# Second layer of a two-layer encoder: score banks, ring slots, and the order of attention work and weight rounding

**Profiler page.** The page is one execution under the profiler, slowest core; times in us unless marked ns, Lnnn a source line. Parts: engine busy times, 40 slices in busy tenths (PEclk is TensorE's granted clock), DMA queues, the critical chain, the costliest instruction groups (busy, mean ns, idle before and its releaser), DMA issues. The chain is left out here.

```text
span 974.0 us, 14362 instructions; the slowest of 8 cores (960.6 to 974.0 us)
## 1 busy us (share of the span) xinstructions
PE 882.0 (91%) x5610; PEld 808.3 (83%) x5610; DVE 606.2 (62%) x871; ACT 533.3 (55%) x1097; POOL 292.6 (30%) x384
## 2 busy tenths in 40 slices
PE   4999959988898999999999999976999987887887
PEld 3999949978788899999899999866999865776665
DVE  4444269657684355556565555554778488989866
ACT  5565465545354555555555555534455476766744
POOL 0001040184955433333234333200112143624300
PEclk9899968999899999999999999977888999999989
DMA  8784256655460100001000000006776598778886
GB/s 255 209 278 151 76 189 182 189 162 150 141 195 2 45 22 23 23 24 43 22 23 23 23 23 22 23 22 214 225 232 202 155 319 264 227 254 264 261 254 218
DMA packets 41618, 137.06 MB, mean 141 GB/s; under 512 B 7888, under 2 KB 8336, under 8 KB 39760
## 3 DMA queue, kind: packets, MB, share of 16 engines
q1 hardware_dynamic: 41552, 136.16, 44.9%
HBM read 135.09 MB, written 1.05 MB: 140 GB/s over the span
## 5 line engine op out<-in xcount | busy, mean ns | idle before, releaser
L129 DVE TENSOR_TENSOR sl_second_w_lo<-ring,sl_second_w_hi 128x1024 fp32r<-128x1024 f32 x136 | 177.4, 1317 | 66.8 <-ACT sl_second_w_hi L122 65.4
L122 ACT ACTIVATE sl_second_w_hi<-ring 128x1024 fp32r<-128x1024 f32 x136 | 142.2, 1057 | 89.6 <-DMA ring<-in_second_blocks 87.8
L141 PE MATMUL la_kv<-kv_w_hi,c_hi 128*128 128x256 f32 x512 | 149.5, 292 | 0.0
L143 PE MATMUL la_kv<-kv_w_hi,c_lo 128*128 128x256 f32 x512 | 144.9, 283 | 0.0
L142 PE MATMUL la_kv<-kv_w_lo,c_hi 128*128 128x256 f32 x512 | 144.8, 283 | 0.0
L151 PE MATMUL q_banks<-q_x_both,q_query_w_hi 128*128 128x384 f32 x320 | 105.9, 399 | 15.0 <-DVE q_query_w_lo L129 8.6
L142 PEld LDWEIGHTS la_kv<-kv_w_lo,c_hi 128*128 128x128 f32 x512 | 97.9, 191 | 0.0
L143 PEld LDWEIGHTS la_kv<-kv_w_hi,c_lo 128*128 128x128 f32 x512 | 97.9, 191 | 0.0
L141 PEld LDWEIGHTS la_kv<-kv_w_hi,c_hi 128*128 128x128 f32 x512 | 97.7, 191 | 0.1
L141 PE MATMUL kl_banks<-kl_latent_w_hi,kl_x_hi 128*128 128x288 f32 x256 | 79.0, 308 | 14.7 <-DVE kl_latent_w_lo L439 13.1
L151 PE MATMUL sl_banks<-qn,sl_second_w_hi 128*128 128x384 f32 x256 | 83.7, 398 | 9.3 <-DVE sl_second_w_lo L129 9.3
(11 more groups left out here) (254 smaller groups left out, 2271.5 us busy)
## 6 DMA issues: line engine op xcount, KB each, us to landing
ring<-in_second_blocks SPq DMA_DIRECT2D x136, 512.0 KB, 5.1
ring<-in_gate_blocks SPq DMA_DIRECT2D x40, 512.0 KB, 4.6
ring<-in_x_rows SPq DMA_DIRECT2D x8, 1024.0 KB, 6.0
kv_w_raw<-in_ukv_blocks SPq DMA_DIRECT2D x16, 512.0 KB, 3.7
x_place<-in_x_tiles SPq DMA_DIRECT2D x6, 1024.0 KB, 6.7
ring<-in_uq_blocks SPq DMA_DIRECT2D x16, 384.0 KB, 3.2
kl_raw<-in_latent_blocks SPq DMA_DIRECT2D x8, 576.0 KB, 11.6
x_place<-in_x_tiles SPq DMA_DIRECT2D x8, 256.0 KB, 12.0
```

The source lines that it names most:

```text
L122: self.nc.scalar.activation(hi, raw, ACT.Copy).then_inc(self.hi_made, 1)
L129: self.nc.vector.tensor_tensor(lo, raw, hi.bitcast(F32), ALU.subtract).then_inc(self.lo_made, 1)
L141: nc.tensor.matmul(to, a_hi, b_hi, start=clear, stop=False, skip_group_check=True)
L143: return nc.tensor.matmul(to, a_lo, b_hi, start=False, stop=last, skip_group_check=True)
```

**Starting point.**

| what | before |
|---|---|
| time, median of 3 (lowest to highest) | 973.59 us (972.68 to 981.04) |
| profiled execution, its own time | 977.17 us |
| profiled execution, span of its slowest core (core 1) | 974.0 us |
| spans of the eight cores | 960.6 to 974.0 us |
| busy share of the span: TensorE, VectorE, ScalarE, GpSimd | 91%, 62%, 55%, 30% |
| 775 to 910 us (queries, gates, attention): TensorE, VectorE, ScalarE, GpSimd busy | 113.49, 116.51, 95.85, 56.73 us of 135 |
| the same stretch: granted clock, DMA busy share, rate | 0.97, 0.79, 260 GB/s |
| 910 to 970 us (output slabs): TensorE, VectorE, ScalarE, GpSimd busy | 51.54, 44.33, 32.63, 6.94 us of 60 |
| the same stretch: granted clock, DMA busy share, rate | 0.94, 0.80, 256 GB/s |
| DMA of second-layer blocks: 136 of 512 KB, median from issue to landing | 5.1 us |

**Reference program.**

```python
x2 = x + (o_first * silu(gate_first)) @ w_o_first          # end of layer one
k, v = split(rmsnorm(x2, kv_g) @ w_kv);  k = rmsnorm(k)     # 4 shared key heads of 64
q, gate = split(rmsnorm(x2, b_g) @ b_w_in)                  # 2048 columns each, 32 heads of 64
q = rmsnorm(q, per head)
s = q @ k.T / 8 + bias                                      # window of 128 keys per chunk of 64 queries
p = softmax([s, sink])[..., :-1]
out = x2 + ((p @ v) * silu(gate)) @ b_w_o
```

**Change tried.** The ring of the second layer gets ten slots for raw blocks and for `lo`, and six for `hi`. Scores and transposed probabilities get two PSUM banks each. From the first query slab on, ScalarE and VectorE do the steps hung on block n before they prepare block n+4. The softmax works in place in `probs`, and `biased` is gone. GpSimd keeps only the small root of the row norms in that phase: ScalarE squares the rows and rounds the gated output, VectorE scales rows and probabilities, lowers the sinks and makes the output's `lo`.

```diff
 class WeightStream:
+        self.hi_depth = hi_depth or depth
-        self.hi = sb(f"{self.name}_hi", [P, self.depth, size], F32R)
+        self.hi = sb(f"{self.name}_hi", [P, self.hi_depth, size], F32R)
     def round(self, act, n):
         act.wait_ge(self.loaded[n % self.depth], 16 * (n // self.depth + 1))
+        if self.hi_depth < self.depth and n >= self.hi_depth:
+            act.wait_ge(self.used, n - self.hi_depth + 1)
...
-        self.ws = WeightStream(nc, "second_w", keep["ring"], blocks, 7, early=2)
+        self.ws = WeightStream(nc, "second_w", keep["long_ring"], blocks, 10, early=2, hi_depth=6)
...
-            TURN, SCORE, PROBS, OUT = 4, 5, 6, 7
+            TURN, OUT = 4, 7
+            SCORE, PROBS = (5, 1), (6, 3)
...
+            at(start_of(Q_SLAB) + 2, "rows_norm", 0)
+                at(queries_end[g] + 2, "rows_norm", g + 1)
...
 GpSimd, per step: the bodies of these leave it
-                            norm_keys()
+                            root(0)
-                            norm_queries(m)
-                        elif what == "score":
-                            lower_sinks(m)
-                        elif what == "invert":
-                            norm_probs(m)
-                        elif what == "o_split":
-                            split_output(m)
+                            root(m + 1)
...
 TensorE
                 def score(u):
-                    if u >= 1:
-                        pe.wait_ge(s_biased, u)
+                    if u >= 2:
+                        pe.wait_ge(s_biased, u - 1)
-                        to = banks[:, SCORE, m * P:(m + 1) * P]
+                        to = banks[:, SCORE[j], m * P:(m + 1) * P]
                 def turn_probs(u):
-                    if u >= 1:
-                        pe.wait_ge(p_split, u)
+                    if u >= 2:
+                        pe.wait_ge(p_split, u - 1)
...
 ScalarE
+                        nc.scalar.activation(row_squares[:, :, :], rows[:, :, 0:SWKV * SWD], ACT.Square).then_inc(rows_squared, 1)
+                        nc.scalar.activation(flat(row_squares[:, :, :]), rows[:, i % 2, :], ACT.Square).then_inc(rows_squared, 1)
+                def round_output(g):
+                    nc.scalar.activation(o_hi[:, g * PAIRS:(g + 1) * PAIRS, 0:OWN], o_gated[:, :, :], ACT.Copy).then_inc(o_hi_made, 1)
...
-                    ws.round(act, n + AHEAD)
+                    if s < Q_SLAB:
+                        ws.round(act, n + AHEAD)
                     if k + PER_BLOCK == KD:
                         take(s, kind, i)
                     for what, m in beside.get(n, ()):
...
+                    if s >= Q_SLAB:
+                        ws.round(act, n + AHEAD)
...
 VectorE
+                def norm_rows(m):
+                    dve.wait_ge(rows_ready, m + 1)
+                        heads = rows[:, (m - 1) % 2, :].rearrange("p (h c) -> p h c", h=GROUP)
+                        nc.vector.tensor_tensor(heads, heads, along(r_rows[:, :], SWD), ALU.mult).then_inc(rows_normed, 1)
...
-                    nc.vector.tensor_tensor(flat(biased[b][:, :, :]), banks[:, SCORE, :], flat(bias[:, b, :, :]), ALU.add)\
+                    nc.vector.tensor_tensor(flat(probs[b][:, :, :]), banks[:, SCORE[b], :], flat(bias[:, b, :, :]), ALU.add)\
+                    nc.vector.tensor_tensor(sink_prob[b][:, :], neg_max[b][:, :], sinks, ALU.subtract).then_inc(lowered, 1)
...
+                    p = probs[b][:, :, :]
+                    nc.vector.tensor_tensor(p, p, along(inverse[b][:, :], P), ALU.mult).then_inc(p_normed, 1)
...
+                def rest_output(g):
+                    nc.vector.tensor_tensor(o_lo[:, heads, 0:OWN], o_gated[:, :, :], o_hi[:, heads, 0:OWN].bitcast(F32),
+                                            ALU.subtract).then_inc(o_split, 1)
...
-                    ws.rest(dve, n + AHEAD)
+                    if s < Q_SLAB:
+                        ws.rest(dve, n + AHEAD)
...
+                    if s >= Q_SLAB:
+                        ws.rest(dve, n + AHEAD)
```

More of the change, by code:

```diff
@@ L74, with __init__ @@
 class WeightStream:
-    def __init__(self, nc, name, ring, blocks, depth, early=0):
+    def __init__(self, nc, name, ring, blocks, depth, early=0, hi_depth=None):
         self.nc, self.name, self.raw, self.blocks, self.depth, self.early = nc, name, ring, blocks, depth, early
+        self.hi_depth = hi_depth or depth
         self.loaded = [nc.alloc_semaphore(f"{name}_loaded{r}") for r in range(depth)]
@@ L113, in slot @@
     def slot(self, n):
-        return (x[:, n % self.depth, 0:self.size(n)] for x in (self.raw, self.hi, self.lo))
+        return (x[:, n % depth, 0:self.size(n)] for x, depth in ((self.raw, self.depth), (self.hi, self.hi_depth), (self.lo, self.depth)))
     def round(self, act, n):
@@ L133, in part @@
         cols = self.blocks[n].shape[2]
-        return (x[:, n % self.depth, k * cols + a:k * cols + b] for x in (self.hi, self.lo))
+        return (x[:, n % depth, k * cols + a:k * cols + b] for x, depth in ((self.hi, self.hi_depth), (self.lo, self.depth)))
 def three_passes(nc, to, left, right, first, last, clear=None):
@@ L1352, in build @@
             neg_sink = sb("neg_sink", [P, SWH // 2])
-            bias = sb("bias", [P, 2, PAIRS, P])
             rows = sb("rows", [P, 2, BANK])
@@ L1365, in build @@
                 hk_hi, hk_lo = (place.enter_context(nc.sbuf_tensor(f"sl_{n}", [P, KD, LIVE], F32R)) for n in ("hk_hi", "hk_lo"))
+            bias = sb("bias", [P, 2, PAIRS, P])
             gate_rows, gate_tanh = sb("gate_rows", [P, BANK]), sb("gate_tanh", [P, BANK])
-            biased, probs, o_t = ([sb(f"{n}{b}", [P, PAIRS, P]) for b in range(2)] for n in ("biased", "probs", "o_t"))
+            probs, o_t = ([sb(f"{n}{b}", [P, PAIRS, P]) for b in range(2)] for n in ("probs", "o_t"))
             pt_hi, pt_lo = ([sb(f"{n}{b}", [P, PAIRS, P], F32R) for b in range(2)] for n in ("pt_hi", "pt_lo"))
@@ L1470, in _ @@
                                 sp.wait_ge(s_biased, u - 1)
+                            else:
+                                sp.wait_ge(ws.used, end_of(KV_SLAB))
                             sp.dma_start(bias[:, u % 2, :, :], io["window_bias"][:, u % 2, u // 2 * PAIRS:(u // 2 + 1) * PAIRS, :])\
@@ L1501, in root @@
                     nc.gpsimd.tensor_tensor(r_rows[:, :], r_rows[:, :], power[:, :], ALU.pow).then_inc(rows_ready, 1)
[L1503 to L1541, removed]
                 pool.wait_ge(consts_made, 4)
@@ L1597, in turn_probs @@
                     pe.wait_ge(p_normed, u + 1)
-                    if u >= 1:
-                        pe.wait_ge(p_split, u)
+                    if u >= 2:
+                        pe.wait_ge(p_split, u - 1)
                     for m in range(PAIRS):
-                        last = nc.tensor.transpose(banks[:, PROBS, m * P:(m + 1) * P], probs[u % 2][:, m, :], ident[:, :])
+                        last = nc.tensor.transpose(banks[:, PROBS[u % 2], m * P:(m + 1) * P], probs[u % 2][:, m, :], ident[:, :])
                     last.then_inc(p_full, 1)
@@ L1685, in take @@
                         nc.scalar.activation(rows[:, i % 2, :], bank(s)[:, 0, :], ACT.Copy, scale=r_x[:, 1:2]).then_inc(rows_taken, 1)
+                        act.wait_ge(rows_taken, i + 2)
+                        act.wait_ge(rows_summed, i + 1)
+                        nc.scalar.activation(flat(row_squares[:, :, :]), rows[:, i % 2, :], ACT.Square).then_inc(rows_squared, 1)
                 def take_gate(g):
@@ L1733, in exp @@
                     for m in range(PAIRS):
-                        nc.scalar.activation(probs[u % 2][:, m, :], biased[u % 2][:, m, :], ACT.Exp, bias=neg_max[u % 2][:, m:m + 1],
+                        nc.scalar.activation(probs[u % 2][:, m, :], probs[u % 2][:, m, :], ACT.Exp, bias=neg_max[u % 2][:, m:m + 1],
                                              accum_out=row_sum[u % 2][:, m:m + 1])
@@ L1737, in exp @@
                     nc.scalar.activation(sink_prob[u % 2][:, :], sink_prob[u % 2][:, :], ACT.Exp).then_inc(exped, 1)
+                def round_output(g):
+                    act.wait_ge(t_free, turn_use[GATE_TURN, g] + 1)
+                    if g == 0:
+                        act.wait_ge(ws.used, end_of(SUB - 1))
+                    nc.scalar.activation(o_hi[:, g * PAIRS:(g + 1) * PAIRS, 0:OWN], o_gated[:, :, :], ACT.Copy).then_inc(o_hi_made, 1)
                 def round_probs(u):
@@ L1742, in round_probs @@
                         act.wait_ge(summed, u - 1)
-                    nc.scalar.activation(flat(pt_hi[u % 2][:, :, :]), banks[:, PROBS, :], ACT.Copy).then_inc(p_hi, 1)
+                    nc.scalar.activation(flat(pt_hi[u % 2][:, :, :]), banks[:, PROBS[u % 2], :], ACT.Copy).then_inc(p_hi, 1)
                 for n in range(AHEAD):
@@ L1758, in _ @@
                             take_gate(m)
+                        elif what == "o_split":
+                            round_output(m)
```

(46 more changed lines are left out.)

**After the run.** New time over old: 0.9897, so faster.

| what | before | after |
|---|---|---|
| time, median (lowest to highest) | 973.13 us (971.35 to 981.04) | 963.61 us (961.92 to 964.53) |
| ratio, 95% interval | | 0.9897 (0.9861 to 0.9932) |
| spans of the eight cores in the profiled execution | 960.6 to 974.0 us | 949.2 to 960.1 us |
| x2 slabs, median of the cores | 80.1 us | 78.4 us |
| kv slab | 26.5 us | 25.9 us |

The account below looks back on a forecast made before the run. From 775 to 910 us VectorE was taken as tightest, busy 116.5 of 135 us; in the output slabs the supply of blocks set the pace. Sum: 973.6 - 7 - 4 - 2 = about 961 us, range 949 to 973.

Parts of the forecast that it names:

- VectorE's work stays about level: Between 775 and 910 us: VectorE takes over about +14 us, subtraction gives -7 us, tiny operations about -3 us; about 121 us of work.
- Of the 14 us of slack I count 7 us as gained: Between 775 and 910 us: two score banks, attention ahead of rounding and deeper loading remove waits; -7 us.
- -4 us for three more slots: Output slabs: the stage begins with about three more blocks in hand, loads near 2 us each; about -4 us.
- -2 us for the split: Output slabs: the output split on faster engines removes part of the 3.3 us wait; about -2 us.
- the way to a slower kernel: Added 14 us of VectorE work not offset, both engines stall on attention steps, TensorE starves: about 982 us; slower, chance 0.10.

**Why the prediction was right or wrong.**

The forecast was 961 us; the measured median was 963.61 us, 9.5 us below the kernel before (ratio 0.9897, interval 0.9861 to 0.9932). The direction and the size held, the size in part by luck: the gain forecast for the queries and gates and for the ring's slots was too large, that for the output split too small, and the order of work, half of the main cause, had no term in the output slabs.

**The main cause.** The gain lies in the output slabs, 66.3 us before and 58.9 after, and it comes from two parts of the change together: attention's steps ahead of the rounding of block n+4, and the output split moved off GpSimd. Put alone into the kernel before, these two gave output slabs of 60.8 us and a lowest time of 961.06 us, where the whole change had 961.92. The ratio of this kernel, 0.9872, has an interval from 0.9726 to 1.0018 and shows nothing by itself, as it rests on two runs. Counted over dies on which all four cores were granted 0.955 of the clock or more, the slowest core took 968.9 us in the kernel before, 966.0 with the order alone, 968.8 with the split alone and 959.0 with both (19, 12, 7 and 3 dies, the three at 958.3 to 959.5, none of the 19 below 965.2). Each alone leaves TensorE waits in the output slabs: with the order alone it stopped for GpSimd's split for 5.5 us on seven of eight cores, against 3.0 us in the mean before; with the split alone it waited for late blocks for 4.6 us in the mean, against 5.1 before.

The two are tied together by the engines: once blocks are in hand, VectorE makes three `lo` back to back, and GpSimd's last rounding, 0.61 us on six of eight cores before, took 3.81 us beside them. Such a stop has two effects behind it. With the ring full the DMA stops too (104 GB/s over the 5 us with a stop of 3.25 us, 3 GB/s behind one of 6.0 us), in a stage in which ScalarE waits for blocks afterwards. And the granted clock falls (0.66 and 0.56 over those 5 us); this is the smaller part. In the mean of the cores the output slabs became 6.6 us shorter, of which 4.8 us were time without a matmul and about 2 us shorter matmuls at the higher clock (0.931 before, 0.969 after). That the lost DMA time comes back later as late blocks, and how much of the 7.4 us it makes, was argued from the rates and not separated by a run.

**VectorE's work stays about level: right.** The forecast let it gain 14 us and lose 10, to about 121 us. The scalings and splits cost 13.6 us by the rows after (5.5 + 2.7 + 1.3 + 1.4 for the four kinds in this stretch, 1.3 for the sinks, and 1.4 for the later splits). The subtraction of `hi` from the weights fell by 123 ns, 62 times, and the tiny addition before the reciprocal by 381 ns, 8 times: 7.6 and 3.0 us. VectorE was busy 116.65 of 135 us, 0.1 us more than before and 4 us less than forecast. The Trainium skill, in "SBUF — State Buffer", section "Who interferes with whom", says that a VectorE instruction with two inputs in SBUF contends with a GpSimd instruction that reads SBUF. The trace agrees: 1,343 ns in the mean with GpSimd at work and 1,220 ns without, and of the eight tiny additions before the four that overlapped a scaling of probabilities on GpSimd took 1.00 us (one 0.67), the other four 0.15 us.

**"Of the 14 us of slack I count 7 us as gained": wrong.** This was the gain for the queries, gates and attention, from VectorE's idle time and a second bank for scores. The query and gate stage fell by 1.6 us, from 135.1 to 133.5. The prediction took TensorE's 8.4 us of waiting for the score bank as time to be had. It was not: the wait took another name. TensorE waited 20.3 us in the stage before and 17.6 after, now 10.8 us of it for the weights' `lo`. With one PSUM bank each for scores and probabilities put back into the changed kernel, 5.9 us of bank waits returned and the stage took 132.7 us, no more than before. What moved from GpSimd beside the output split even cost: with the row and probability scalings, the squares and the sinks back on GpSimd the stage took 130.7 us and the kernel 961.4 us at the median, 2.2 us less (the intervals of the two ratios overlap, the stage times of the cores do not), with VectorE's subtraction at 1,323 ns again. So busy time that stays level is not the same as a chain of steps that stays level. In every variant of the changed kernel the stage took 130.7 to 133.5 us; what holds it there was not settled.

**The output slabs, -4 us for three more slots and -2 us for the split: the sum was right by an error each way.** The slabs gave 7.4 us. With seven slots put back alone, the kernel lost 1.4 us (965.0 us at the median). With the split put back alone, compared with the kernel that differs in nothing else, it lost 6.3 us (967.7 against 961.4), 3.8 us of it in the output slabs by the profiled executions. The three slots were over-sized, the split under-sized, because it was priced by the wait of 3.3 us in the trace before, where late blocks stood beside it. Once blocks were in hand the same wait was 6.0 us on all eight cores, as GpSimd's rounding took 3.81 us beside three VectorE subtractions, where it had taken 0.61 to 1.54 us before. With the split on ScalarE and VectorE the wait was 2.5 us.

**The order of work was given no term of its own.** It was named beside the second score bank, as removing the wait for that bank in the query and gate stage, and as the way to a slower kernel, with engines stalled at the head of their queues; in the output slabs it was given nothing. In truth it is half of the pair that carries the gain. Ten slots can nearly stand in for it: in the changed kernel with rounding first but ten slots the time was 963.4 and 966.8 us, with seven slots and attention first 965.0, and with seven slots and rounding first 968.75 us at best, 0.9987 of the time before. Of the gain some 3 us were left in that kernel, counted over dies at the usual clock (967.8 against 970.9 us).

**What to carry to other kernels.**

A wait in a trace is the last of several that stood side by side; before it is counted as gained, ask what the engine would wait for next, and put the part back alone to see whether its time returns. In an in-order queue, place work whose inputs come from another engine's current step ahead of work that waits for a transfer, or give the transfer more slots; here one of the two kept all but about 1.5 us. A stop of TensorE at a stage's border can cost more than its length, as a full ring stops the transfers and the clock falls behind it: a stop 3.5 us longer (6.0 against 2.5) went with 3.8 us more in the output slabs of the profiled executions and 6.3 us more between the medians. So move the last dependent step before such a border to the engine that does it quickest, and leave the rest where it overlaps.

**What the runs showed of the hardware.**

- GpSimd's 128x512 rounding from SBUF took 0.61 us on six cores of the kernel before, while VectorE waited for blocks, 1.60 us beside other VectorE work, and 3.81 us on all eight cores of a kernel in which VectorE ran three subtractions with two SBUF inputs back to back (3.48 us); it ended 0.5 us after the third. The loss falls on either side: VectorE's own subtraction was at 1,343 ns in the mean with GpSimd at work and 1,220 ns without.
- A VectorE addition of two 128x4 tiles in SBUF took 0.15 us with GpSimd idle and 1.00 us (0.67 once) when it overlapped GpSimd's scaling of a 128x512 tile, four times each; the mean of 537 ns in the profile hides the two cases.
- TensorE stopped for 6.0 us and the granted clock was 0.75 and 0.56 of 2.4 GHz over the two stretches of 5 us that hold the stop and its end, then 1.00; a 128x512 matmul took 0.63 us right behind the stop and 0.39 us from 3 us later on. The Trainium skill's page "TensorE: Matmul & The Clock Gate", in its Part 1 on the clock gate, gives two states, full and half rate, set by how busy the array has been; these rows agree.
